# Two of the eight k pairs of each gate-and-up slice as seven block products in place of eight

### What is the reference?

```python
def swiglu(h, w_gate, w_up, w_down):
    return (jax.nn.silu(h @ w_gate) * (h @ w_up)) @ w_down

def reference(x, ...):
    for l in range(DEPTH):
        h = rms_norm(x, norm1_w[l])
        x = x + mixer(h, l, w_in[l], ...)
        h = rms_norm(x, norm2_w[l])
        x = x + swiglu(h, w_gate[l], w_up[l], w_down[l])
    return x
```

### What does the change do?

In slices 1 to 10 (not in the first) the k pairs 6 and 7 of gate and up become steps of their own: a slice has 6 gate chunks, 2 x 4 pair steps and 6 up chunks, 20 steps instead of 16 chunks. A pair takes two k tiles, two token tiles, and gate and up as a 2 x 2 by 2 x 2 block product, and forms it from seven products of three matmuls each instead of eight. The four summed blocks of the activations are built once, in the first slice. The four summed weight tiles of a pair are formed by VectorE in place in `w_raw`, and are then split into hi and lo as before. The seven results lie in six further accumulations and are combined by VectorE, with one copy by ScalarE, during steps 16 and 17 and at the start of the next slice. The weights in memory are laid out so that the two chunks of a pair hold gate and up side by side.

```diff
 # TensorE
+            def pair(n, j):
+                c, k = PAIR_STEP[j], PAIR_K[j]
+                begin, end = j == 0, j == 1
+                pe.wait_ge(lo_done, n + (c + 1))
+                three(q1, *tile(k, 0), c % SPLIT, 0, begin, end).then_inc(chunk_used, 1)
+                pe.wait_ge(lo_done, n + (c + 2))
+                three(acc[0], *tile(k + 1, 0), (c + 1) % SPLIT, 0, False, end)
+                three(acc[2], *summed(E3, j), (c + 1) % SPLIT, 1, begin, False).then_inc(chunk_used, 1)
+                pe.wait_ge(lo_done, n + (c + 3))
+                three(q5, *summed(E5, j), (c + 2) % SPLIT, 0, begin, end)
+                three(q7, *summed(E7, j), (c + 2) % SPLIT, 1, begin, end).then_inc(chunk_used, 1)
+                pe.wait_ge(lo_done, n + (c + 4))
+                three(acc[1], *tile(k + 1, 1), (c + 3) % SPLIT, 0, False, end)
+                three(q6, *summed(E6, j), (c + 3) % SPLIT, 1, begin, end).then_inc(chunk_used, 1)
...
 # ScalarE: the first step of a pair copies half a chunk
+            def step_hi(i, c):
+                act.wait_ge(chunk_used, i * STEPS + (STEP0 + c - (SPLIT - 1)))
...
+                    if m == 0:
+                        landed(i, r)
+                        act.activation(dst[:, 0:NG], w_raw[:, r % RAW, 0:NG], ACT.Copy).then_inc(hi_done, 1)
+                    if m == 1:
+                        landed(i, r + 1)
+                        act.activation(dst, w_raw[:, (r + 1) % RAW, :], ACT.Copy).then_inc(hi_done, 1)
+                    if m == 2:
+                        act.wait_ge(t13_ready, i * 2 + (j - 1))
+                        act.activation(dst, w_raw[:, r % RAW, :], ACT.Copy).then_inc(hi_done, 1)
+                    if m == 3:
+                        act.wait_ge(t4_ready, i * 2 + (j - 1))
+                        act.activation(dst, w_raw[:, (r + 1) % RAW, :], ACT.Copy).then_inc(hi_done, 1)
...
 # VectorE
             def hidden(i):
+                ups = (seven[:, 2, :], seven[:, 1, :])
                 for t in range(TT):
+                    dve.tensor_tensor(ups[t], acc[2 + t][:], ups[t], ALU.add).then_inc(evac_step, 1)
...
+            def weight_sums(i, j, m):
+                r = PAIR_RAW[j]
+                b = w_raw[:, r % RAW:r % RAW + 2, :].rearrange("p a (h n) -> p (a h) n", h=2)
+                dve.wait_ge(lo_done, i * STEPS + (STEP0 + PAIR_STEP[j] + m + 1))
+                if m == 0:
+                    q = (r + 1) % RAW
+                    dve.wait_ge(raw_landed[q], i * (4 * 16) + 16 * (FF0 // RAW + 1 + (r + 1) // RAW))
+                    dve.tensor_tensor(b[:, 0:2, :], b[:, 0:4:3, :], b[:, 1:2, :].to_broadcast([P, 2, NG]),
+                                      ALU.add).then_inc(t13_ready, 1)
+                if m == 1:
+                    dve.wait_ge(t13_ready, i * 2 + (j - 1))
+                    dve.tensor_tensor(b[:, 3, :], b[:, 0, :], b[:, 3, :], ALU.add).then_inc(t2_ready, 1)
+                    dve.wait_ge(t2_ready, i * 2 + (j - 1))
+                    dve.tensor_tensor(b[:, 2, :], b[:, 3, :], b[:, 2, :], ALU.add).then_inc(t4_ready, 1)
+
+            def ff_slice(i):
+                for c in range(STEPS):
+                    step_lo(i, c)
+                    for j in range(2):
+                        if c - PAIR_STEP[j] in (0, 1):
+                            weight_sums(i, j, c - PAIR_STEP[j])
+                    if c == LAG - 1:
                         hidden(i)
+                    if c == LAG + 2:
                         hidden_lo(i)
+                    if c == 13 + LAG:
+                        dve.wait_ge(q1_copied, i)
...
+                        dve.tensor_tensor(seven[:, 1, :], aux[1][:], seven[:, 0, :], ALU.subtract).then_inc(evac_step, 1)
+                        dve.tensor_tensor(scaled[:, 0, :], acc[0][:], seven[:, 0, :], ALU.add).then_inc(pre_ready, 1)
...
+                        dve.tensor_tensor(seven[:, 0, :], aux[0][:], seven[:, 1, :], ALU.subtract).then_inc(evac_step, 1)
+                    if c == 13 + LAG + 1:
+                        dve.tensor_tensor(seven[:, 2, :], aux[3][:], seven[:, 1, :], ALU.add).then_inc(evac_step, 1)
...
+                        dve.tensor_tensor(scaled[:, 1, :], acc[1][:], seven[:, 0, :], ALU.add).then_inc(pre_ready, 1)
...
+                        dve.tensor_tensor(seven[:, 1, :], seven[:, 2, :], aux[0][:], ALU.subtract).then_inc(evac_step, 1)
```

More of the change, by code:

```diff
@@ L70 @@
 CHUNKS = DOWN0 + 2 * KF
+STEPS = 6 + 4 + 4 + 6
+STEP0 = FF0 + FF_CHUNKS - STEPS
+DOWN_STEP0 = STEP0 + FF_SLICES * STEPS
+PAIR_STEP = (6, 10)
+PAIR_RAW = (6, 8)
+PAIR_K = (12, 14)
+RELEASE = (-3, -2, -1, 0, 1, 2, 3, 4, 5, 6, 9, 10, 13, 14, 15, 16)
+E7, E5, E6, E3 = range(4)
 R_N1, R_N2, R_MN, R_AN, R_CW, R_CB, R_QN, R_KN, R_LAM = 0, 16, 32, 40, 48, 80, 88, 89, 90
@@ L145, in hybrid_block_kernel @@
         one_col = small[:, 154:155]
-        sb("line_pad", [24 + 608])
+        sb("line_pad", [24 + 96])
         start = ExitStack()
@@ L199, in hybrid_block_kernel @@
         hid_hi = sb("hid_hi", [KF, SEQ], F32R, ff)
-        sb("hid_pad", [1024], F32, ff)
         hid_lo = sb("hid_lo", [KF, SEQ], F32R, ff)
+        seven = sb("seven", [3, NG], F32, ff)
+        sum_hi = hid_hi[:, KF - 4:KF, :].rearrange("p k s -> p (k s)")
+        sum_lo = hid_lo[:, KF - 4:KF, :].rearrange("p k s -> p (k s)")
         ff.close()
@@ L205, in hybrid_block_kernel @@
         aux = [ctx.enter_context(nc.psum_tensor(f"aux{i}", [P, NG], F32)) for i in range(4)]
+        e_step = sem("e_step")
+        e_summed = sem("e_summed")
+        e_hi_done = sem("e_hi_done")
+        e_lo_done = sem("e_lo_done")
+        t13_ready = sem("t13_ready")
+        t2_ready = sem("t2_ready")
+        t4_ready = sem("t4_ready")
+        q1_copied = sem("q1_copied")
+        pre_ready = sem("pre_ready")
+        evac_step = sem("evac_step")
         first_landed = sem("first_landed")
@@ L328, in _ @@
                 load(slice(n, n + 1), n % RAW)
-            with sp.Fori(2, CHUNKS // RAW) as i:
+            with sp.Fori(2, (FF0 + FF_CHUNKS) // RAW) as i:
                 for k in range(RAW):
@@ L332, in _ @@
                     load(bass.ds(i * RAW + k, 1), k)
+            with sp.Fori(1, FF_SLICES) as i:
+                for j in range(FF_CHUNKS):
+                    sp.wait_ge(lo_done, i * STEPS + (STEP0 + RELEASE[j]))
+                    load(bass.ds(i * FF_CHUNKS + (FF0 + j), 1), j % RAW)
+            with sp.Fori(0, 2 * KF // RAW) as i:
+                for k in range(RAW):
+                    sp.wait_ge(lo_done, i * RAW + (DOWN_STEP0 + k - (RAW - 1)))
+                    load(bass.ds(i * RAW + (DOWN0 + k), 1), k)
             for j in range(8):
@@ L590, in _, with first_slice @@
                     turn(res[:, :, NG * (g - 1):NG * g], aux[0:2], turned)
-            def ff_slice(i, first):
-                n = i * FF_CHUNKS + FF0
+            def first_slice():
                 for c in range(FF_CHUNKS):
-                    if c == 0 and not first:
-                        pe.wait_ge(gate_act, i * 2)
-                    if c == 0 and first:
+                    if c == 0:
                         pe.wait_ge(x1_ready, 6)
-                    if c == GC and not first:
-                        pe.wait_ge(hid_ready, i * 2)
-                    if c == GC and first:
+                    if c == GC:
                         pe.wait_ge(x1_ready, 8)
-                    if first and c in (0, 2, 4, 6):
+                    if c in (0, 2, 4, 6):
                         pe.wait_ge(turn_lo, 6 + c)
@@ L607, in ff_slice @@
                     k = 2 * (c % GC)
-                    chunk(n + c, c % SPLIT, [[b] for b in banks], (k, k + 1), 1, act_hi, act_lo,
+                    chunk(FF0 + c, c % SPLIT, [[b] for b in banks], (k, k + 1), 1, act_hi, act_lo,
                           c % GC == 0, c % GC == GC - 1)
-                    if c == LAG and first:
+                    if c == LAG:
                         pe.wait_ge(x1_ready, 8)
@@ L613, in ff_slice, with three @@
                         turn(res[:, :, NG * 3:NG * 4], aux[0:2], turned)
-                    if c == LAG and not first:
-                        turn_hidden(i)
+            def three(bank, hi, lo, slot, half, start, stop):
+                cols = slice(NG * half, NG * (half + 1))
+                pe.matmul(bank[:], hi, w_lo[:, slot, cols], start=start, stop=False)
+                pe.matmul(bank[:], lo, w_hi[:, slot, cols], start=False, stop=False)
+                return pe.matmul(bank[:], hi, w_hi[:, slot, cols], start=False, stop=stop)
@@ new lines, in tile, with summed @@
+            def tile(k, t):
+                tok = slice(P * t, P * (t + 1))
+                return act_hi[:, k, tok], act_lo[:, k, tok]
+            def summed(e, j):
+                cols = slice(2 * P * e + P * j, 2 * P * e + P * (j + 1))
+                return sum_hi[:, cols], sum_lo[:, cols]
+            q1, q5, q7, q6 = aux[2], aux[3], aux[0], aux[1]
+            def pair(n, j):
```

(177 more changed lines are left out.)

### What does the profiler show before the change?

One profiled execution on the slowest core, in us unless ns is written; L12 is line 12 of the kernel. 1 busy time (PEld: TensorE's weight loads), 2 busy tenths in 40 slices (PEclk: granted clock), 3 DMA queues, 4 the chain that ended last, 5 costly groups with the idle time before them and its releaser, 6 DMA issues.

```text
span 1139.6 us, 14479 instructions
## 1 busy us (share of the span) xinstructions
PE 1126.9 (99%) x5080; PEld 931.9 (82%) x5080; DVE 601.3 (53%) x687; ACT 538.1 (47%) x667; POOL 4.5 (0%) x20
## 2 busy tenths in 40 slices
PE   8999999899999999999999999999999999999998
PEld 6888887788888888888888888888888888888886
DVE  5676456664566655454454554554544544454443
ACT  7565476554554454444444434444444443333332
POOL 1000000000000000000000000000000000000000
PEclk9999999999999999999999999999999999999999
DMA  9555444554455556556555565565555556555564
GB/s 350 194 179 185 148 148 140 178 180 156 158 184 183 186 173 212 186 186 194 184 193 188 181 202 184 185 198 185 186 186 191 186 194 199 188 195 192 196 192 130
DMA packets 59795, 212.45 MB, mean 186 GB/s; under 512 B 6752, under 2 KB 6752, under 8 KB 59760
## 3 DMA queue, kind: packets, MB, share of 16 engines
q1 hardware_dynamic: 59552, 211.84, 56.6%
q10 hardware_dynamic: 144, 0.05, 0.0%
q0 software_dynamic: 64, 0.07, 0.0%
HBM read 209.83 MB, written 2.10 MB: 186 GB/s over the span
## 4 chain that ended last, share of the span: by engine, by line
PE 95%; DVE 2%; DMA 1%; ACT 1%; issue 0%; ACTq 0%
PE acc L390 27%; PE acc L393 27%; PE acc L392 27%; PE aux L392 3%; PE aux L390 3%; PE aux L393 3%; PE aux L404 2%; DMA w_raw<-in_weights 1%; DVE w_lo L925 1%; DVE conv L1093 0%; DMA par<-in_params 0%; PE aux L454 0%; ACT w_hi L660 0%; DVE res L1246 0%; PE aux L506 0%
## 5 line engine op out<-in xcount | busy, mean ns | idle before, releaser
L925 DVE TENSOR_TENSOR w_lo<-w_raw,w_hi 128x1024 fp32r<-128x1024 f32 x391 | 477.3, 1225 | 453.9 <-ACT w_hi L667 333.3
L667 ACT ACTIVATE w_hi<-w_raw 128x1024 fp32r<-128x1024 f32 x256 | 271.3, 1061 | 359.3 <-PE acc L393 227.1
L390 PE MATMUL acc<-w_lo,act_hi 128*128 128x512 f32 x1088 | 428.8, 394 | 6.1 <-DVE w_lo L925 5.9
L393 PE MATMUL acc<-w_hi,act_hi 128*128 128x512 f32 x1088 | 424.6, 390 | 0.0
L392 PE MATMUL acc<-w_hi,act_lo 128*128 128x512 f32 x1088 | 424.0, 390 | 0.0
L390 PEld LDWEIGHTS acc<-w_lo,act_hi 128*128 128x128 f32 x1088 | 204.7, 188 | 51.4 <-issue 5.1
L393 PEld LDWEIGHTS acc<-w_hi,act_hi 128*128 128x128 f32 x1088 | 204.5, 188 | 43.0
L392 PEld LDWEIGHTS acc<-w_hi,act_lo 128*128 128x128 f32 x1088 | 204.8, 188 | 41.3
L660 ACT ACTIVATE w_hi<-w_raw 128x1024 fp32r<-128x1024 f32 x135 | 140.9, 1057 | 79.1 <-PE acc L393 68.9
L390 PE MATMUL acc<-w_lo,hid_hi 128*128 128x512 f32 x176 | 68.6, 390 | 0.0
L393 PE MATMUL aux<-w_hi,hid_hi 128*128 128x512 f32 x176 | 68.5, 389 | 0.0
(11 more groups left out here) (200 smaller groups left out, 546.2 us busy)
## 6 DMA issues: line engine op xcount, KB each, us to landing
w_raw<-in_weights SPq DMA_DIRECT2D x391, 512.0 KB, 3.5
res<-in_x SPq DMA_DIRECT2D x4, 512.0 KB, 10.5
out<-res SPq DMA_DIRECT2D x8, 256.0 KB, 3.8
xt<-in_x_turned SPq DMA_DIRECT2D x3, 512.0 KB, 8.7
xt<-in_x_turned SPq DMA_DIRECT2D x2, 256.0 KB, 4.2
w_raw<-in_weights SPq DMA_DIRECT2D x2, 256.0 KB, 4.1
w_if<-in_gate_w POOLq DMA_DIRECT2D x1, 64.0 KB, 6.7
par<-in_params ACTq DMA_DIRECT2D x1, 47.0 KB, 3.9
```

The costliest lines, as they stand in the source:

```text
L390: pe.matmul(bank[:], hi[:, k, tok], w_lo[:, slot, cols], start=first and kk == 0, stop=False)
L393: mm = pe.matmul(bank[:], hi[:, k, tok], w_hi[:, slot, cols], start=False, stop=last and kk == len(kts) - 1)
L667: act.activation(w_hi[:, c % SPLIT, :], w_raw[:, c % RAW, :], ACT.Copy).then_inc(hi_done, 1)
L925: dve.tensor_tensor(w_lo[:, slot, :], w_raw[:, slot, :], w_hi[:, slot, :].bitcast(F32), ALU.subtract).then_inc(lo_done, 1)
```

### What were the times without the change?

| | before |
|---|---|
| median of the timed runs | 1141.04 us (1140.14 to 1141.43) |
| the profiled execution's own time | 1141.34 us |
| span of the profiled execution | 1139.6 us |
| TensorE matmul busy, of the span | 1126.9 us, 99% |
| VectorE busy | 601.3 us, 53% |
| ScalarE busy | 538.1 us, 47% |
| TensorE in the chain that ended last | 95% |
| granted TensorE clock, mean | 0.998 |
| HBM traffic over the span | 186 GB/s |

### What was predicted before the run?

TensorE was taken to bound the kernel. Each slice saves 1.36 us but waits 2.2, a loss of 0.85, or 8.5 us in ten slices: 1149 us, range 1140 to 1156.

### What happened to the run time?

Slower: a run takes 0.99% more time than it did.

The change made the kernel slower: 1152.03 us (1151.84 to 1153.47) against 1140.92 us of the kernel before on the same chip (the median of four runs; the 1141.04 in the table above is that of three of them), a ratio of 1.0099 with a 95% interval of 1.0086 to 1.0111. That is 11.1 us more, where 60 matmuls fewer should have given 13.6 us. Ten slices carry the change, so a slice takes 1.11 us longer although it has 1.36 us less for TensorE: about 2.5 us of new waiting in each slice.

A forecast was written before the change was run, and what follows sets the result against it.

The forecast's parts named there:

- What bounds the kernel: Whole span: TensorE bounds the kernel at one matmul per 0.227 us; 60 matmuls fewer remove 13.6 us of its time.
- What VectorE pays for a pair: Each pair's splits and weight sums: about 6.9 us of VectorE, against 4.76 us of TensorE.
- Where the lead begins: Start of the pairs: VectorE, held behind hid_lo, begins them 1.9 us after the fifth gate chunk begins.
- Where the sum fell short: Second pair's third step: split done 12.4 us after VectorE's entry, TensorE out at 17.2, a wait of 2.2 us a slice.
- The other side: Both pairs: summing operations run shorter or overlap, the lead covers them, 13.6 us saved, 1127.4 us; chance of faster 0.14.
- The combining of seven results: After the pairs: combining falls under 12-matmul steps, where VectorE has room again; no time was added for it.
- The nearest rival: Ahead of hid_lo: VectorE's 4.5 us idle causes the waits; earlier transposes give near 1128 us; posed with the experiments, no chance given.

### Why was the prediction right?

**The main cause.** The change adds three weight sums per pair to VectorE and puts two such pairs back to back. VectorE then needs 6.97 us for a pair (from 599.64 to 606.61 in the trace after) where TensorE needs 4.76, and the four slots of split weights hold too little lead for two such excesses in a row. TensorE waits 2.5 us a slice for `w_lo` and had 1.36 to gain: the kernel took 1152.03 us against 1140.92, 11.1 us lost in ten slices. With the sums cut to one column it took 1126.62 us where the kernel before took 1140.06; with all sums in place, two gate chunks put between the pairs and the transposes two steps earlier, 1127.97. The earlier transposes alone gave 1143.16, so the spacing of the pairs is worth most of it.

**What bounds the kernel.** The forecast was that TensorE does, at one matmul per 0.227 us, and that 60 fewer are worth 13.6 us. With the weight sums cut to one column the kernel gained 13.4 us. Right.

**What VectorE pays for a pair.** The forecast was 6.9 us, by the split of 1,024 floats at 1.23 us and 512-wide operations at 0.68 (the durations that it lists add to 6.96); measured 6.97. The sums took 1.225 and 0.691 us. The Trainium skill, page "VectorE: DVE Perf Modes", section "The TRN2 errata — SBUF-src ops pay a fixed extra latency per instruction", gives an fp32 add of two tensors as (N + 151) / 0.96 ns and 691 ns at 512; by that formula a 1,024-wide one is estimated at 1,224, and this trace agrees with both to 1 ns. The Trainium skill, same page, section "The perf-mode tier table (the rule you actually need)", gives the two-tensor operation in fp32 only the base mode, and no row here shows a faster one.

**Where the lead begins.** The forecast had VectorE enter the pairs 1.9 us after the fifth gate chunk begins, because `hid_lo` stands ahead of them in its fixed order. Measured in the trace after: the fifth chunk begins at 597.70, and VectorE's half split, the first operation of the pairs, follows straight on `hid_lo` at 599.64, 1.94 later. Right. With the transposes two steps earlier it was the four slots that bounded the lead, so `hid_lo` is only the first of two bounds.

**Where the sum fell short.** The forecast had the decisive split, of the second pair's third step, done 12.4 us after that entry, and TensorE out of the pairs 17.2 us after the fifth chunk began. Measured: 612.37 - 599.64 = 12.73, and 615.30 - 597.70 = 17.6. The 12.4 stood without its working; the durations that the forecast lists add to 12.7 up to that split. In the trace, neighbours that wait for nothing overlap by 0.08 us and those that wait for the one before stand up to 0.15 apart, and the two nearly cancel. So the wait is 2.54 us where 2.2 was forecast, and the loss 11.1 us where 8.5 was: 1152.0 against the 1149 named, inside the range. The mechanism held, and this one term was 0.3 us a slice too small.

**The other side.** The strongest way to a faster kernel was that the sums run shorter or overlap enough for the lead to cover the pairs, 1127.4 us. They took the durations forecast, and what overlapped was lost again in hand-overs. That time is nevertheless nearly what the kernel takes when the lead does cover them: 1127.97 with the pairs apart.

**The combining of seven results** was forecast to cost nothing beneath steps of 12 matmuls. The kernel with the sums on one column (1126.62 us) and the one with the pairs apart (1127.97) both keep it, and with the pairs apart TensorE shows no gap between 520 and 860 us.

**The nearest rival** was VectorE's 4.5 us of idle time ahead of `hid_lo` in every slice. With the transposes two steps earlier that wait was gone and the kernel still took 1143.16 us, 3.1 more than before: VectorE then waited for slots of `w_hi` that TensorE had not yet freed. An early start gave back a third of the wait. That the four slots kept the rest is read from the waits of that trace; more slots were not tried.

### What carries over to other kernels?

When TensorE's work is traded for VectorE's, compare the two in the stretch where the trade is made and not over the span: here VectorE was 53% busy before the change and 64% after it, and still fell 2.2 us behind in each pair. A buffer of few slots carries nearly one such excess and not two: with the second pair's sums left out the kernel took 1131.06 us, with both pairs' 1152, with none 1126.62. Where the heavy steps could be spread among steps in which the helper engine has room (and the transposes came earlier), the saving came through in nearly full size: 12.1 of 13.6 us.

### What did the runs show of the hardware?

A wait between two operations of VectorE has a price of its own. In the timeline of VectorE after the change, a split that waits for nothing still to come starts 1.14 us behind the 1,024-wide sum ahead of it (600.47 and 601.61), though that lasts 1.22, so the two overlap by 0.08 us. The next sum waits for this split, equally long, and starts 1.25 us behind it (602.86): 0.11 us more. Between 512-wide sums that depend on each other it is 0.73 us (602.86 and 603.59), between such a sum and a split that doesn't depend on it 0.61 (603.59 and 604.20): 0.12 us more. After the longer stops, at full granted clock, TensorE's first matmul is recorded with 0.50 us and the next starts 0.34 us behind it instead of 0.227, some 0.1 us of restart for each.
